# Second feed-forward half: gate and up by seven block products, down with its whole contraction

## What was changed

The call of `ffn` for the second half is replaced by a new function, `ffn_two`; the first half keeps `ffn`. In its first part it multiplies x, cut into 2 by 2 blocks (512 features by 544 tokens), by pairs of hidden blocks, cut into 2 by 2 blocks (512 by 128), with seven block products in place of eight (22 phases: gate and up of 11 pairs). The sums and differences that this takes are made by VectorE, of x once at the start, of the weights and of the products in each phase. The residual x goes to DRAM (`x_d`) and so do the hidden outputs (`h_d`). In its second part each token slice reads its hidden outputs back, and each half of the output blocks (four PSUM banks) sums over all 22 hidden blocks in PSUM; rows of the down weights are loaded and split again for each slice. The closing normalization of a slice runs under the products of the next. Names and buffers of the output product before it move (`output_buffers`), with the same sizes. The diff, cut to its core:

```diff
+TOKS = NT // 2
+QT = NT // 4
+PAIRS = FB // 2
+PHASES = 2 * PAIRS
+RING = 5
+UNITS = 7 * PHASES
+HALF_UNITS = SLICES * 2 * FB
+BLOCKS = 2 * FB
...
+def ffn_two(nc, name, w_gate, w_up, w_down, res, homes, raws, ident, ones_mean, fresh, store, h_d, x_d):
...
+        gate, temps = res[:, 0:4, TOKS:2 * TOKS], res[:, 0:4, 0:TOKS]
+        first_p, sum_w, sum_v, third_p = (temps[:, a, :] for a in range(4))
...
+            for k in range(0, KT, 2):
+                sp.wait_ge(s["shifted_in"], k + 2)
+                sp.dma_start(x_d[k:k + 2].rearrange("k p c -> p k c"), res[:, k:k + 2, 0:NT]
+                             ).then_inc(s[f"x_out{k // 4}"], 16)
+            for j in range(PAIRS):
+                pair("g", j + 1)
+                pair("u", j + 1)
+                if j == PAIRS - 1:
+                    half_rows(4)
+                sp.wait_ge(s["multiplied"], j + 1)
+                for f in range(2):
+                    sp.dma_start(h_d[2 * j + f].rearrange("p (t c) -> p t c", t=2), gate[:, 2 * f:2 * f + 2, :]
+                                 ).then_inc(s["h_out"], 16)
...
+            def split_load(sl, c):
+                g = PAIRS * sl + c
+                w = USED[sl]
+                if g >= 2:
+                    pool.wait_ge(s["split"], g - 1)
+                if sl == 0:
+                    pool.wait_ge(s["h_out"], 32 * (c + 1))
+                if g == 0:
+                    pool.wait_ge(s["row_summed"], FB)
+                pool.dma_start(raw_h[:, g % 2, :, 0:w],
+                               h_d[2 * c:2 * c + 2, :, sl * SL:sl * SL + w].rearrange("f p c -> p f c")
+                               ).then_inc(s[f"h_in{g % 2}"], 16)
...
+            def product(q, i):
+                n = 7 * q + i
+                b = (0, 1, 2, 0, 1, 2, 3)[i]
+                pe.wait_ge(wlo_done, n + 1)
+                if q == 0:
+                    pe.wait_ge(s["x_made"], i + 1)
+                elif i in (0, 1, 2, 6):
+                    pe.wait_ge(summed, 7 * q - 7 + {0: 3, 1: 4, 2: 6, 6: 7}[i])
+                if i == 6 and q in MEAN_AT:
+                    pe.wait_ge(s["mean_kept"], MEAN_AT.index(q) + 1)
+                if i == 3:
+                    pe.wait_ge(copied, 2 * q + 1)
+                if i == 4:
+                    pe.wait_ge(summed, 7 * q + 1)
+                if i == 5:
+                    pe.wait_ge(copied, 2 * q + 2)
+                for k in range(4):
+                    for p, (w, x) in enumerate(((w_hi, 0), (w_hi, 1), (w_lo, 0))):
+                        for a in range(2):
+                            last = pe.matmul(ps[:, 2 * b + a, 0:QT], w[:, n % RING, k * P:(k + 1) * P],
+                                             forms[i][x][:, k, a * QT:(a + 1) * QT],
+                                             start=k == 0 and p == 0, stop=k == 3 and p == 2)
+                last.then_inc(done, 1)
...
+            def half_unit(n):
+                p, k = divmod(n, FB)
+                sl, unit = p // 2, UNITS + n
+                pe.wait_ge(wlo_done, unit + 1)
+                if p % 2 == 0:
+                    pe.wait_ge(s["split"], PAIRS * sl + k // 2 + 1)
+                for a in range(4):
+                    bank = 4 * (p % 2) + a
+                    if k == 0 and p < 2:
+                        if a in (0, 2):
+                            pe.wait_ge(summed, 7 * PHASES - 7 + (4 if p == 0 else 7))
+                    elif k == 0:
+                        pe.wait_ge(s["added"], 4 * (p - 2) + a + 1)
+                        if p in (3, 5) and a == 0:
+                            pe.wait_ge(s["rows_made"], 3 * (sl - 1) + 3)
+                    w, h = USED[sl], split_place(sl) + k
+                    for i, (wt, x) in enumerate(((w_hi, 0), (w_hi, 1), (w_lo, 0))):
+                        last = pe.matmul(ps[:, bank, 0:w], wt[:, unit % RING, a * P:(a + 1) * P],
+                                         splits[:, h, x, 0:w], start=k == 0 and i == 0, stop=k == FB - 1 and i == 2)
+                    if k == FB - 1 and a < 3:
+                        last.then_inc(s["down_filled"], 1)
+                last.then_inc(done, 1)
...
+            for q in range(PHASES):
+                for i in range(7):
+                    product(q, i)
+                    if i == 2 and q in MEAN_AT:
+                        pe.wait_ge(summed, 7 * q)
+                        residual_mean(MEAN_AT.index(q))
+            for n in range(HALF_UNITS):
+                for sl in range(2):
+                    if n == 44 * (sl + 1) + 8:
+                        pe.wait_ge(s["added"], 8 * sl + 8)
+                        pe.wait_ge(s["squares_summed"], 7 * sl + 7)
+                        variances(sl, 4)
+                if n in tile_at:
+                    sl, t = tile_at[n]
+                    if t == 0:
+                        pe.wait_ge(s["weighted"], 8 * sl + 8)
+                    if t == 1:
+                        pe.wait_ge(s["rooted"], sl + 1)
+                    if t == 2:
+                        pe.wait_ge(s["rows_made"], 3 * sl + 1)
+                    for half in range(2):
+                        turn(sl, t, half, (6, 4, 6)[t] + half)
+                half_unit(n)
...
+            def half_high(n):
+                if n >= HALF_UNITS:
+                    return
+                unit = UNITS + n
+                act.wait_ge(s[f"half_in{n % 4}"], 16 * (n // 4 + 1))
+                act.wait_ge(done, unit - RING + 1)
+                k = n % FB
+                act.activation(w_hi[:, unit % RING, :], raw_half[:, n % 4, :], ACT.Identity,
+                               bias=row_mean[:, k:k + 1]).then_inc(whi_done, 1)
...
+            def phase(q):
+                if q >= 1:
+                    if q % 2 == 1:
+                        act.wait_ge(summed, 7 * q - 4)
+                    else:
+                        act.wait_ge(s["multiplied"], q // 2)
+                else:
+                    act.wait_ge(s["x_out0"], 32)
+                    act.wait_ge(s["x_mixed"], 1)
+                    act.wait_ge(s["x_made"], 1)
+                act.wait_ge(done, 7 * q + 1)
+                act.activation(pieces(first_p), two(0), ACT.Copy).then_inc(copied, 1)
+                high(q, 5)
+                high(q, 6)
+                act.wait_ge(done, 7 * q + 3)
+                if q % 2 == 1:
+                    act.wait_ge(summed, 7 * q - 2)
+                act.activation(pieces(third_p), two(2), ACT.Copy).then_inc(copied, 1)
+                high(q + 1, 0)
...
+                if q % 2 == 0:
+                    act.wait_ge(summed, 7 * q + 7)
+                    act.activation(gate, gate, ACT.Silu).then_inc(s["silu_done"], 1)
...
+            def low_x(i):
+                dve.wait_ge(s["xhi_made"], i + 1)
+                dve.tensor_tensor(forms[i][1][:, :, :], x_part(i) if i in (0, 3, 5) else mixed[i][:, :, :],
+                                  forms[i][0][:, :, :].bitcast(F32), ALU.subtract).then_inc(s["x_made"], 1)
+
+            def scale(k):
+                dve.scalar_tensor_tensor(res[:, k, 0:NT], res[:, k, 0:NT], fresh.gb[:, 0, k:k + 1],
+                                         fresh.rstd[:, 0:NT], ALU.mult, ALU.mult).then_inc(s["scaled_in"], 1)
+
+            def mix_x(out, a, b):
+                dve.tensor_tensor(mixed[out][:, :, :], a, b, ALU.subtract).then_inc(s["x_mixed"], 1)
...
+            def phase(q):
+                upper, j = q % 2 == 1, q // 2
+                if q >= 1:
+                    mix(q, 4)
+                    low(q, 5)
+                    low(q, 6)
+                else:
+                    mix(0, 4)
+                    low(0, 5)
+                    low(0, 6)
+                dve.wait_ge(copied, 2 * q + 1)
+                dve.wait_ge(done, 7 * q + 2)
+                if upper:
+                    dve.wait_ge(summed, 7 * q)
+                elif q:
+                    dve.wait_ge(s["multiplied"], j)
+                else:
+                    dve.wait_ge(s["x_out0"], 32)
+                dve.tensor_tensor(pieces(sum_v), pieces(first_p), two(1), ALU.add).then_inc(summed, 1)
+                low(q + 1, 0)
+                dve.wait_ge(copied, 2 * q + 2)
+                dve.wait_ge(summed, 7 * q + 1)
+                dve.tensor_tensor(sum_w, sum_v, third_p, ALU.add).then_inc(summed, 1)
...
+                dve.wait_ge(done, 7 * q + 4)
+                if not upper and q:
+                    dve.wait_ge(s["h_out"], 32 * j)
...
+                if upper:
+                    dve.wait_ge(s["silu_done"], j + 1)
+                    dve.wait_ge(summed, 7 * q + 7)
+                    dve.tensor_tensor(gate, gate, temps, ALU.mult).then_inc(s["multiplied"], 1)
...
+            low(0, 0)
+            for k in range(KT):
+                scale(k)
+            low_x(0)
+            x11, x12 = res[:, 0:4, 0:TOKS], res[:, 0:4, TOKS:2 * TOKS]
+            x21, x22 = res[:, 4:8, 0:TOKS], res[:, 4:8, TOKS:2 * TOKS]
+            dve.wait_ge(s["shifted_in"], 4)
```

(99 more changed lines are left out.)

473 lines of the change are left out of this document (added).

## What the kernel has to compute

```python
def swiglu(x, w_gate, w_up, w_down):
    return (jax.nn.silu(x @ w_gate) * (x @ w_up)) @ w_down

def ffn_half_step(x, w_gate, w_up, w_down, g, b):
    return layer_norm(DEEP_ALPHA * x + 0.5 * swiglu(x, w_gate, w_up, w_down), g, b)
...
        xp = ffn_half_step(xp, ffn1_w_gate[l], ffn1_w_up[l], ffn1_w_down[l], ln1_g[l], ln1_b[l])
...
        xp = ffn_half_step(xp, ffn2_w_gate[l], ffn2_w_up[l], ffn2_w_down[l], ln3_g[l], ln3_b[l])
```

## The kernel as it stood

| | before |
|---|---|
| time, median of 3 runs (lowest to highest) | 3014.75 us (3014.38 to 3017.82) |
| the profiled execution: its time / its span | 3016.83 us / 3015.1 us |
| TensorE busy | 2786.9 us (92%), 17300 matmuls |
| VectorE / ScalarE / GpSimd busy | 1537.9 us (51%) / 880.1 us (29%) / 279.0 us (9%) |
| mean granted TensorE clock | 0.956 of full speed |
| DMA | 190.97 MB, mean 63 GB/s |

### One profiled run, no edit

One profiled execution on the slowest core, in us unless ns is written; L12 is line 12 of the kernel. 1 busy time (PEld: TensorE's weight loads), 2 busy tenths in 40 slices (PEclk: granted clock), 3 DMA queues, 4 the chain that ended last, 5 costly groups with the idle time before them and its releaser, 6 DMA issues. The chain is left out here.

```text
span 3015.1 us, 44482 instructions
## 1 busy us (share of the span) xinstructions
PE 2786.9 (92%) x17300; PEld 2559.6 (85%) x17300; DVE 1537.9 (51%) x2426; ACT 880.1 (29%) x1450; POOL 279.0 (9%) x503
## 2 busy tenths in 40 slices
PE   6999999999989999968798788797899999999998
PEld 6999999999988789953588655467899999999998
DVE  5333333333364688847777578555464333333336
ACT  2111111111132557722354544352231111111113
POOL 0000000000510000006000000572000000000000
PEclk9999999999979999957899899899899999999999
DMA  3111111111222122225111101585011111111111
GB/s 111 57 42 43 42 43 43 43 43 43 77 76 74 44 66 72 94 70 134 46 29 32 57 16 29 162 243 166 22 49 56 43 43 50 43 43 44 49 36 60
DMA packets 258973, 190.97 MB, mean 63 GB/s; under 512 B 55439, under 2 KB 236895, under 8 KB 258758
## 3 DMA queue, kind: packets, MB, share of 16 engines
q1 hardware_dynamic: 203750, 105.74, 12.4%
q0 software_dynamic: 24320, 70.95, 7.4%
q10 hardware_dynamic: 30688, 11.27, 1.4%
HBM read 161.67 MB, written 26.22 MB: 62 GB/s over the span
## 5 line engine op out<-in xcount | busy, mean ns | idle before, releaser
L681 DVE TENSOR_TENSOR ffn_hidden<-ffn_hidden,ffn_ps_b 128x1092 f32<-128x1092 f32 x44 | 56.9, 1292 | 382.6 <-PE ffn_ps_b L86 382.6
L510 ACT ACTIVATE ffn_hi_d<-ffn_raw_d,ffn_row_mean 128x1024 fp32r<-128x1024 f32 x40 | 46.1, 1153 | 579.2 <-DVE ffn_row_mean L615 579.2
L528 ACT ACTIVATE ffn_h_hi<-ffn_hidden 128x1092 fp32r<-128x1092 f32 x44 | 49.2, 1118 | 479.9 <-DVE ffn_hidden L681 479.9
L251 POOL DMA_DIRECT2D ffn_raw_d<-in_ffn_w_down x40 | 21.3, 533 | 1555.7 <-DVE ffn_lo_d L624 1412.4
L86 PE MATMUL ffn_ps_a<-first_x_hi,ffn_hi_g 128*128 128x364 f32 x528 | 118.1, 332 | 10.5 <-DVE ffn_lo_g L609 5.8
L86 PE MATMUL ffn_ps_a<-mixer_mix_hi,ffn_hi_g 128*128 128x364 f32 x528 | 118.0, 332 | 10.3 <-DVE mixer_mix_lo L749 8.0
L86 PE MATMUL ffn_ps_a<-mixer_mix_lo,ffn_hi_g 128*128 128x364 f32 x528 | 117.1, 330 | 0.0
L86 PE MATMUL ffn_ps_a<-first_x_lo,ffn_hi_g 128*128 128x364 f32 x528 | 117.1, 330 | 0.0
L86 PE MATMUL ffn_ps_a<-mixer_mix_hi,ffn_lo_g 128*128 128x364 f32 x528 | 116.8, 330 | 0.0
L86 PE MATMUL ffn_ps_a<-first_x_hi,ffn_lo_g 128*128 128x364 f32 x528 | 116.6, 329 | 0.0
L86 PE MATMUL ffn_ps_b<-first_x_lo,ffn_hi_u 128*128 128x364 f32 x528 | 116.2, 328 | 0.0
(11 more groups left out here) (719 smaller groups left out, 6948.4 us busy)
## 6 DMA issues: line engine op xcount, KB each, us to landing
ffn_raw_d<-in_ffn_w_down POOLq DMA_DIRECT2D x40, 512.0 KB, 3.8
first_ffn_raw_g<-in_ffn_w_gate SPq DMA_DIRECT2D x21, 512.0 KB
first_ffn_raw_u<-in_ffn_w_up SPq DMA_DIRECT2D x21, 512.0 KB, 3.9
second_ffn_raw_g<-in_ffn_w_gate SPq DMA_DIRECT2D x21, 512.0 KB
second_ffn_raw_u<-in_ffn_w_up SPq DMA_DIRECT2D x21, 512.0 KB, 3.9
scratch_qkv<-first_res POOLq DMA_DIRECT2D x12, 544.0 KB, 3.0
delta_cur<-scratch_qkv SPq DMA_DIRECT2D x8, 768.0 KB, 5.5
ats_k_raw<-in_cache_k POOLq DMA_DIRECT2D x96, 64.0 KB, 3.2
```

Of the source, the lines that this page charges most:

```text
L251: eng.dma_start(dst, src).then_inc(raw_in[kind], 16)
L510: act.activation(d_hi[:, k, :], raw["d"][:, :], ACT.Identity, bias=row_mean[:, k:k + 1]).then_inc(whi_done["d"], 1)
L528: act.activation(h_hi[:, par, fb, :], act_buf[:, fb, :], ACT.Copy).then_inc(hhi_done, 1)
L681: dve.tensor_tensor(hid, hid, ps_b[:, :, 0:SL], ALU.mult).then_inc(mul_done, 1)
```

## On the chip

New time over old: 0.9914, so faster.

| | before | after |
|---|---|---|
| time, median of 4 runs (lowest to highest) | 3014.57 us (3010.84 to 3017.82) | 2985.93 us (2982.97 to 2989.91) |
| ratio, 95% interval | | 0.9914 (0.9900 to 0.9929) |
| the profiled execution: its time / its span | 3016.83 / 3015.1 us | 2987.13 / 2985.4 us |
| TensorE busy, matmuls | 2786.9 us, 17300 | 2725.9 us, 17822 |
| VectorE / ScalarE busy | 1537.9 / 880.1 us | 1700.8 / 1053.4 us |

The kernel is 28.6 us (0.9%) faster, the interval of the ratio lies wholly under 1, and 2986 us was forecast.

The account below looks back on a forecast made before the run. The prediction took TensorE to bound the second half. Its terms, -52 (matmuls) + 27 (head) - 3 (tail), gave -28 to -30 us, so 2986 us, expected within 2966 to 3008 us; faster 0.83, same 0.04, slower 0.13.

Parts of the forecast that it names:

- the head: Start of the second half: preparation delays the first sum about 45 us, first phase ends near 58 us, 27 us given back.
- the change from gate and up to the down product: Between the second half's two parts: small stalls come at the change of parts and slices, about 5 us.
- the pauses of the old loop: Boundaries of the present loop in the second half: small stalls there go, about 5 us.
- the tail: After the last down product, 27 us now: about 14 us remains, 44 turnings move under the products, 3 us less.
- The matmuls: Gate and up, second half: 3696 matmuls of 272 columns at 0.128 us each, 473 us instead of 525, 52 us less.
- the 0.015 us: Gate and up matmuls: the part of 0.1657 us beyond 0.151 us for 363 columns at 2.4 GHz, taken as fixed.
- the fifth product: In the head: needs VectorE's first sum, about 45 us of preparation later, for its bank.
- The rival that would have made it slower: Shorter matmuls stay at 0.140 us or more, paced by weights or PSUM waits: 44 us more, 3030 us; slower 0.13.

## Afterwards

### Why the prediction was right, and where it was off

The time is 28.6 us lower because TensorE streams fewer columns. With seven block products in place of eight, the gate and up products of the second half are 3696 matmuls of 272 columns in place of 3168 of 363: more instructions, but 7/8 of the columns. At the measured spacing they take 3696 x 0.1252 = 463 us in place of 525 us, 62 us less. That TensorE paces this part is shown, not only argued: with the seventh product of each of the 22 phases issued twice, 528 matmuls more, a phase took 24.06 us instead of 21.04 us and the second half took 65.9 us longer, which is 528 x 0.125 us. VectorE's additional sums hid behind TensorE. Of the 62 us, the head (from VectorE's first scaling of x to the end of the first phase) took back 27 us and the change from gate and up to the down product 18 us, 45 us together; the pauses of the old loop, 8 us, and the tail, 3 us, returned about 11 us. These pieces are read off the two traces; of them, experiments bear out the products, the 18 us and 5 us of the head.

- **The matmuls were forecast at 0.128 us each, 52 us saved: mis-sized.** They took 0.1252 us, 62 us saved. The forecast took the 0.015 us by which the old matmul exceeds one column per cycle for a fixed piece; two widths now give a line instead: (0.1657 - 0.1252)/(363 - 272) = 0.00045 us per column and 0.004 us fixed. At 2.4 GHz, the full level that the profile grants in these stretches, a cycle is 0.00042 us, so most of what lies above one column per cycle grows with the columns. The Trainium skill, page "TensorE: Matmul & The Clock Gate", section "Back-to-back issue gap", states columns / 2.4 + 2.5 ns for the isolated gap of a single matmul, an estimate of 116 ns at 272 columns; the stream measured here, with a weight load for every matmul, takes 125 ns, 8% more, and the measurement decides.
- **The head was forecast to end its first phase near 58 us after the first scaling: it took 57 us.** Eight scalings, four mixes, seven low parts and the weight steps did lie ahead of VectorE's first sum of products (made 47 us after the scaling began, 45 us were forecast). A phase at full pace takes 21 us, and the old head lost about 9 us, so the head costs (57 - 21) - 9 = 27 us, as forecast. One detail was different: the forecast said that the fifth product would be held, for its bank, by VectorE's first sum. In the trace the fourth was held already, by ScalarE's copy of the first product, which stood behind the last forms of x. With the copy and the first sum moved ahead of those forms the head became 5.3 us shorter, and there the fifth product did wait for the first sum, 3.8 us.
- **The change from gate and up to the down product, and the changes of token slices, were forecast to cost what the pauses at the old loop's boundaries had cost, about 5 us each: mis-sized, 18 us against 8 us.** Before, from the first matmul at 2188.3 us to the last at 2988.0 us, 799.7 us passed for 787 us of products, 2 us of residual means and 3 us at the low clock; the other 8 us are what is left for the boundaries (TensorE's waits there name 4.3 us on VectorE's additions and 2.3 us without a named releaser), and they went. After, TensorE stood still twice behind the change to the down product. First for 6.3 us: the loads of the down weights for units 5 and later (a unit is 12 matmuls of one hidden block) are issued by SyncE behind the store of the last hidden outputs, and SyncE waits there for the last multiplication. The Trainium skill, page "DMA: Bandwidth & Descriptors", section "Anatomy of one DMA — SWDGE (gpsimd) path", says that a wait on a semaphore happens on the issuing sequencer, before the transfer is dispatched; the trace agrees for SyncE, as the row of loads starts at 2690.9 us, behind the store of the last pair at 2687.3 us and two loads for the closing normalization. Then for 6.5 us: VectorE, at unit 10 of its order, waited for the residual to come back from memory (landed at 2725.4 us) to centre it, and made no weight part meanwhile. Behind each gap matmuls ran slower for a while (72 in 14.93 us, then 432 in 74.40 us, together 5.8 us over 0.1657 us each). With the loads for units 5 to 8 issued ahead of the store, and the centring at unit 19, both gaps were gone and the second half was 18.3 us shorter; how much each of the two moves gave alone was not measured.
- **The tail was forecast at 3 us less, and came out so, through two terms that were off.** From the last down matmul to the end it takes 18 us now (27 us before, 14 us forecast), and 48 turnings and the variances of two slices, 6 us in all, moved under the products (44 turnings and 10 us forecast). The turnings were priced at 0.23 us each, from a row in the tail of the kernel before. There the granted clock was 0.50. Under the products, at full clock, eight took 0.87 us, 0.11 us each.

So the forecast total (its terms add to 28 us less) is right partly by luck: the products saved 10 us more than forecast, and the change of parts cost 13 us more, of which the old boundaries paid 3 us. The rival that would have made it slower, matmuls that do not shorten below 0.140 us, did not come about: at 0.1252 us, without a gap from phase to phase, neither weight loads nor PSUM waits held them to that.

### What to carry to other kernels

Where TensorE runs without gaps, as in these phases, fewer columns pay in full, by the spacing of whole runs of matmuls, even if there are more instructions (62 us here); what the cut needs in preparation is free only while that engine has other work, and has to be priced by itself at the head, where it has none (27 us here). At a change of stage, look for an issuer or an in-order engine that holds early work behind a late wait: moving four loads ahead of a store, and a late wait down VectorE's order, gave 18.3 us more here, with not one operation less. Before a row is used as a price, read the clock of the stretch that it comes from: a turning took 0.23 us at a granted clock of 0.50 and 0.11 us at 1.00.

### What was not expected of the hardware

The spacing of these single-pass matmuls follows the columns almost alone: 0.1252 us at 272 and 0.1657 us at 363 columns, with a weight load for every matmul (17822 of each). At the lower of the two levels nothing lies above one column per cycle: in the head, between 2194.9 and 2198.4 us, the granted clock was 0.50 and matmuls of 272 columns started 0.226 us apart, and 272 columns at 1.2 GHz are 0.227 us. At 2.4 GHz they are 0.113 us, and 0.1252 us was measured. So the 0.012 us above it shows at the full level alone; where it comes from stays open. And the place of a short gap is seen behind it: after 6.3 us of standing still the granted clock of 2700 to 2710 us was 0.80, and the next 72 matmuls took 14.93 us where 11.93 us is usual, so that each gap cost about 9 us.
